# Adding the norms' epsilon on VectorE, and moving GpSimd's two weight splits behind the second norm

### What does this kernel compute?

```python
def layer_norm(x, gain, bias):
    xf = x.astype(jnp.float32)
    mu = jnp.mean(xf, axis=-1, keepdims=True)
    xc = xf - mu
    var = jnp.mean(jnp.square(xc), axis=-1, keepdims=True)
    return (xc * lax.rsqrt(var + LN_EPS) * gain + bias).astype(x.dtype)

for i in range(DEPTH):
    mix = retention_mixer(...) if i % N_MIXERS == 0 else swa_mixer(...)
    x = layer_norm(DEEPNORM_ALPHA * x + mix, ln_gain[i, 0], ln_bias[i, 0])
    ffn = hier_moe(x, ...)
    x = layer_norm(DEEPNORM_ALPHA * x + ffn, ln_gain[i, 1], ln_bias[i, 1])
```

### What was edited?

Epsilon is added by VectorE right behind the aggregate, in the group norms and the four norms; VectorE waits for its aggregate first, and not for the addition. GpSimd does the power alone. GpSimd's two low parts, which stood ahead of the second norm in its program, stand behind the powers of both of its tiles.

```diff
-                    nc.vector.bn_aggr(mean_var[:, t, :], stats[:, t, 0, :]).then_inc(gn_stats, 1)
+                    then(nc.vector.bn_aggr(mean_var[:, t, :], stats[:, t, 0, :]))
+                    ts(var_eps[:, t:t + 1], mean_var[:, t, 1:2], LN_EPS, None, ALU.add).then_inc(gn_stats, 1)
...
-                    nc.vector.bn_aggr(mean_var[:, t, :], stats[:, t, :, :].rearrange("p a b -> p (a b)"))\
-                        .then_inc(ln_stats, 1)
-
-                    dve.wait_ge(ln_stats, 2 * n + t + 1)
+                    then(nc.vector.bn_aggr(mean_var[:, t, :], stats[:, t, :, :].rearrange("p a b -> p (a b)")))
+                    ts(var_eps[:, t:t + 1], mean_var[:, t, 1:2], LN_EPS, None, ALU.add).then_inc(ln_stats, 1)
...
             def inverse_std(t):
 
-                nc.gpsimd.tensor_scalar(var_eps[:, t:t + 1], mean_var[:, t, 1:2], LN_EPS, None, ALU.add)\
-                    .then_inc(pool_const, 1)
-                count[0] += 1
-                pool.wait_ge(pool_const, count[0])
                 return nc.gpsimd.tensor_tensor(rstd[:, t:t + 1], var_eps[:, t:t + 1], minus_half[:, :],
                                                ALU.pow)
...
-            def layer_norm(n):
+            def layer_norm(n, before_rows=None):
                 for t in range(TT):
                     pool.wait_ge(ln_stats, 2 * n + t + 1)
                     if n == 0:
                         pool.wait_ge(y_ready, 2 * HR)
                     inverse_std(t).then_inc(ln_rstd, 1)
+                if before_rows is not None:
+                    before_rows()
                 if n < 3:
...
             layer_norm(0)
-            for p in range(FIRST_BY_POOL):
-                pool.wait_ge(swa_w_high, p + 1)
-                nc.gpsimd.tensor_tensor(swa_w_parts[:, p, 1, :], swa_piece(p),
-                                        swa_w_parts[:, p, 0, :].bitcast(F32), ALU.subtract)\
-                    .then_inc(swa_w_low_pool, 1)
-            layer_norm(1)
+
+            def first_low_parts():
+                for p in range(FIRST_BY_POOL):
+                    pool.wait_ge(swa_w_high, p + 1)
+                    nc.gpsimd.tensor_tensor(swa_w_parts[:, p, 1, :], swa_piece(p),
+                                            swa_w_parts[:, p, 0, :].bitcast(F32), ALU.subtract)\
+                        .then_inc(swa_w_low_pool, 1)
+
+            layer_norm(1, first_low_parts)
```

More of the change, by code:

```diff
@@ L1450, in _ @@
             pool.wait_ge(pool_const, 1)
-            count = [1]
             def inverse_std(t):
-                nc.gpsimd.tensor_scalar(var_eps[:, t:t + 1], mean_var[:, t, 1:2], LN_EPS, None, ALU.add)\
-                    .then_inc(pool_const, 1)
-                count[0] += 1
-                pool.wait_ge(pool_const, count[0])
                 return nc.gpsimd.tensor_tensor(rstd[:, t:t + 1], var_eps[:, t:t + 1], minus_half[:, :],
```

### What did one profiled run look like?

The page is one execution under the profiler, slowest core; times in us unless marked ns, Lnnn a source line. Parts: engine busy times, 40 slices in busy tenths (PEclk is TensorE's granted clock), DMA queues, the critical chain, the costliest instruction groups (busy, mean ns, idle before and its releaser), DMA issues.

```text
span 648.3 us, 7090 instructions
## 1 busy us (share of the span) xinstructions
PE 564.0 (87%) x2756; PEld 385.8 (60%) x2756; DVE 288.4 (44%) x479; ACT 188.5 (29%) x309; POOL 37.0 (6%) x49
## 2 busy tenths in 40 slices
PE   3989999999999569999999579676966999999980
PEld 3979797897788557453433278563855753533430
DVE  5836566485555751122212466656366212212126
ACT  4445353444343231211001223452213121111010
POOL 0000000000000200000000411300011000000002
PEclk9999999999999758999999969856895899999996
DMA  8996455454355513998999975300321359899911
GB/s 322 417 419 222 138 188 180 144 177 148 130 195 205 244 47 130 371 424 329 424 420 420 423 307 188 104 27 1 95 101 65 119 207 421 349 401 420 424 61 65
DMA packets 22498, 153.48 MB, mean 237 GB/s; under 512 B 3008, under 2 KB 3392, under 8 KB 4416
## 3 DMA queue, kind: packets, MB, share of 16 engines
q1 hardware_dynamic: 20880, 146.14, 58.2%
q0 software_dynamic: 576, 4.19, 1.7%
q10 hardware_dynamic: 1008, 2.69, 1.1%
HBM read 151.97 MB, written 1.05 MB: 236 GB/s over the span
## 4 chain that ended last, share of the span: by engine, by line
PE 81%; DVE 8%; issue 4%; POOL 4%; ACT 2%; DMA 1%; DVEq 0%; POOLq 0%; SPq 0%; ACTq 0%
PE ps L585 17%; PE ps L475 14%; PE ps L607 9%; PE ps L456 8%; PE ps L527 6%; PE ps L647 6%; PE ps L619 4%; PE ps L804 4%; PE ps L557 2%; PE ps L543 1%; PE ps L763 1%; POOL swa_work L1494 1%; POOL var_eps L1455 1%; PE ps L733 1%; PE ps L663 1%
## 5 line engine op out<-in xcount | busy, mean ns | idle before, releaser
L1047 DVE TENSOR_TENSOR ret_parts<-ring_low,ret_parts 128x1024 fp32r<-128x1024 f32 x64 | 78.2, 1224 | 74.1 <-ACT ret_parts L866 73.9
L585 PE MATMUL ps<-ring_low,moe_work 128*64 128x512 f32 x400 | 100.2, 594 | 3.3 <-issue 1.7
L866 ACT ACTIVATE ret_parts<-ring_low 128x1024 fp32r<-128x1024 f32 x64 | 67.8, 1059 | 100.4 <-PE ps L475 59.4
L475 PE MATMUL ps<-ret_parts 128*128 128x512 f32 x384 | 90.1, 394 | 1.7 <-issue 1.7
L475 PEld LDWEIGHTS ps<-ret_parts 128*128 128x128 f32 x384 | 71.8, 188 | 18.1 <-issue 3.6
L585 PEld LDWEIGHTS ps<-ring_low,moe_work 128*64 128x64 f32 x400 | 32.0, 137 | 56.7 <-issue 56.4
L1300 DVE TENSOR_TENSOR moe_parts<-ps,moe_parts 128x512 fp32r<-128x512 f32 x32 | 20.6, 685 | 86.7 <-ACT moe_parts L971 86.7
L456 PE MATMUL ps<-ret_parts 128*128 128x256 f32 x384 | 49.4, 293 | 10.2 <-DVE ret_parts L1047 10.2
L971 ACT ACTIVATE moe_parts<-ps 128x512 fp32r<-128x512 f32 x32 | 17.4, 594 | 137.4 <-PE ps L607 137.4
L456 PEld LDWEIGHTS ps<-ret_parts 128*128 128x128 f32 x384 | 48.8, 201 | 10.3 <-DVE ret_parts L1047 10.2
L607 PE MATMUL ps<-ring_low,moe_work 128*64 128x512 f32 x176 | 43.8, 598 | 1.8 <-DVE moe_work L1292 1.8
(11 more groups left out here) (168 smaller groups left out, 594.0 us busy)
## 6 DMA issues: line engine op xcount, KB each, us to landing
ring_low<-in_w_moe_in SPq DMA_DIRECT2D x50, 1024.0 KB, 8.4
ring_low<-in_w_ret_in SPq DMA_DIRECT2D x23, 1024.0 KB, 9.7
ring_low<-in_w_moe_out SPq DMA_DIRECT2D x22, 1024.0 KB, 10.4
ring_high<-in_w_moe_in SPq DMA_DIRECT2D x14, 1024.0 KB, 9.1
ring_high<-in_w_moe_out SPq DMA_DIRECT2D x10, 1024.0 KB, 8.0
ring_low<-in_w_ret_out SPq DMA_DIRECT2D x8, 1024.0 KB, 4.8
ln_rows<-in_ln_rows POOLq DMA_DIRECT2D x4, 1024.0 KB, 6.0
ring_low<-in_w_swa_in SPq DMA_DIRECT2D x3, 1024.0 KB, 15.9
```

Of the source, the lines that this page charges most:

```text
L475: last = mm(ps[:, (2 * j + t) % 3, :], xT_parts[:, a, 2 * i + k, t * P:(t + 1) * P], w[:, b, k, :], start=(i == 0 and k == 0 and n == 0), ...
L585: last = mm(ps[e * SLOTS:(e + 1) * SLOTS, 4 + i % 2, :], xsT[:, half * KT // 2 + k, (2 * i + e) * SLOTS:(2 * i + e + 1) * SLOTS], w[e][:, ...
L866: af(w_parts[:, p % SPLIT_BUFS, 0, :], ring_low[:, u % RET_RING, p % 2 * PIECE:(p % 2 + 1) * PIECE], ACT.Copy).then_inc(w_high, 1)
L1047: tt(w_parts[:, b, 1, :], ring_low[:, u % RET_RING, p % 2 * PIECE:(p % 2 + 1) * PIECE], w_parts[:, b, 0, :].bitcast(F32), ALU.subtract).th ...
```

### How long did it take before?

| what | value |
|---|---|
| time, median of 3 runs (lowest to highest) | 648.19 us (647.15 to 649.61) |
| the profiled execution's span | 648.3 us |
| TensorE matmul / VectorE / ScalarE / GpSimd busy | 564.0 / 288.4 / 188.5 / 37.0 us |
| share of the chain that ended last: TensorE / VectorE / GpSimd | 81% / 8% / 4% |
| epsilon on GpSimd (L1455), power (L1459), 16 each | 12.3 us, 9.1 us |
| low parts on GpSimd (L1483), 2 | 4.7 us, 2390 ns each |
| second norm, tile 0: aggregate of the statistics (L1169) | starts at 370.25 us, takes 0.21 us |
| first norm, tile 1: epsilon on GpSimd and its power end; TensorE's transposes of tile 1 begin | 221.21 us; 223.16 us |

### What did the forecast say?

TensorE sets the kernel's end, idling behind VectorE and GpSimd in each norm. Terms -0.9 + 2.4 = +1.5 us, less some weight for VectorE getting in first, gave 649.4 us, between 647.4 and 651.8 us.

### What happened to the run time?

Run time stayed within half a per cent, up by 0.24%.

The changed kernel took 650.61 us, median of 20 executions (648.49 to 651.78), against 648.89 us for the kernel before, measured beside it 20 times (646.98 to 649.98). The ratio is 1.0024, with a 95% interval of 1.0014 to 1.0034: 0.9 to 2.2 us slower. The profiled execution of the changed kernel has a span of 649.0 us.

A forecast was written before the change was run, and what follows sets the result against it.

The forecast's parts named there:

- milder case: VectorE gets in ahead of GpSimd's low parts in the second norm; TensorE then waits about 1 us for piece 0.
- The gain from the epsilon: Epsilon moved from GpSimd to VectorE in the four norms: 0.15 us gained in each of six tiles, 0.9 us in all.
- The mechanism: VectorE's L1175, reading two SBUF operands, holds GpSimd's epsilon (1.31 us) before and will hold the power after.
- the tail behind it: Power ends 0.45 to 0.57 us behind L1175, against 0.74 before; VectorE's addition pushes L1175 back about 0.1 us.
- The count of six: Tiles whose chain counts in full: both in the second and fourth norm, only tile 0 in the first and third.
- The low parts gain nothing by moving: Ahead of the second norm they ended at 370.56 us, when GpSimd would have begun anyway: no gain.
- The loss: L1180 of the second norm's tile 1 probably waits for one low part, 2.37 us, delaying transposes and all of attention.
- strongest way to the slower side: Both low parts run ahead of L1180 and TensorE's idle time lowers its clock: about 652.5 us; slower overall 0.10.
- The second low part free under the first weight piece's products: GpSimd's second low part, behind the second norm's powers, runs under piece 0 and costs nothing.

### Why was the prediction right?

The forecast was 649.4 us from 648.19 us, no change that matters, as the sum of a gain of 0.9 us and a loss of 2.4 us, with some weight for a milder case (VectorE gets in ahead of the low parts); the kernel came out at 650.61 us against 648.89 us. It was right in direction and in the kind of reason: a small gain from the epsilon, and a larger loss because GpSimd's low parts delay VectorE's last pass. Both terms were too small: the gain measured 1.5 us by the stages and 2.5 us by the medians, the loss 4.2 us. That the forecast change (1.2 us) still came near the measured one (1.7 us) is luck, since the errors offset each other.

**The main cause.** The kernel became slower because GpSimd's two low parts, placed behind the second norm's powers, run against VectorE's last pass over tile 1, and each of the pass's two halves waits for one of them. The pass (multiply by the inverse deviation, add the bias, in two halves of 512 columns) took 5.59 us and not 1.41, and TensorE, which waits for each half to transpose it, starts the attention's products 15.13 us after the norm's first statistics and not 11.46. With the low parts alone moved, the kernel took 652.81 us against 649.00 us (ratio 1.0070, interval 1.0046 to 1.0093) with the pass at 5.51 us; with the epsilon alone moved it took 646.52 us (ratio 0.9961) with the pass at 1.41 us. With both moved, but GpSimd made to wait until the pass was done, it took 648.36 us.

**The gain from the epsilon: forecast 0.15 us in each of six tiles, 0.9 us.** The mechanism was right. VectorE's subtraction of the mean has two inputs in SBUF and held what GpSimd did beside it: before, the epsilon (1.31 us, and 0.22 us in the group norms), and now the power (1.52 us, and 0.56 us in the group norms). Mis-sized was the tail behind it: the power ended 0.40 us behind the subtraction, and the forecast had 0.45 to 0.57 us (0.74 before). Less the 0.08 us by which the new addition pushes the subtraction back, that is 0.26 us a tile: from the first statistics to the first transposes of tile 0 in the second norm it was 4.50 us before and is 4.25 us after. Six tiles make 1.5 us. The count of six held: in the first norm TensorE's transposes of tile 1 began at 223.16 us before and at 223.18 us after, with nothing gained, and in the fourth norm both tiles together took 10.12 us before and 9.60 us after, to the end of the last pass. The kernel with the epsilon alone was faster by 1.5 to 3.6 us by its interval. Whether there is more than 1.5 us behind it isn't settled: in its profile the granted clock was up by 504 us, in that of the kernel before not until 507 us, with the third norm starting at 479.1 us in both, and one profile of each can't tell an effect from chance.

**The low parts gain nothing by moving.** Right. In the kernel with the epsilon alone they stand in their old place, and GpSimd still sat idle for 0.22 us ahead of the first power.

**The loss: forecast 2.4 us, one low part.** This is the term that was mis-sized most. The forecast let VectorE wait for the first low part and then run both halves. In the trace it ran one half, and then GpSimd's second low part, already waiting, took the next turn: the pass grew by 4.18 us. The forecast named the case that both low parts cost VectorE as its strongest way to the slower side, at 652.5 us, with a lower TensorE clock; that the two low parts and the two halves would alternate was not in it. What showed this was the pass written as a single instruction: it took 3.32 us, waited for one low part only, and the kernel took 648.86 us. Against the kernel with the epsilon alone the changed kernel lost 0.0063 of the time by the two ratios, 4.1 us, so by these ratios nearly all of the 4.18 us reached the end. The lower clock of that case showed no price: from TensorE's first attention product to GpSimd's first rotation step it was 10.48 us before and is 10.22 us after, and to the third norm's first statistics 98.67 and 98.08 us.

**The second low part free under the first weight piece's products.** Wrong in the changed kernel, where it held the second half of the pass. It isn't free behind the pass either: where GpSimd waited for the pass to end, TensorE waited 1.15 us for its first piece (the forecast had about 1 us for a case in which VectorE gets in first), and GpSimd's second low part held VectorE's next low part, 3.27 us in place of 1.22.

**VectorE and GpSimd in SBUF.** The Trainium skill, GPSIMD Engine Reference, section Key points, says that GpSimd shares its SBUF interfaces with VectorE and that they contend where VectorE's instruction has two SBUF inputs. The traces agree: the pass over `z` and `ln_rows`, both in SBUF, grew from 1.41 to 5.59 us beside the low parts, while a subtraction with one input in PSUM kept its 0.65 us.

### What carries over to other kernels?

When work is moved on GpSimd to free a chain, look at what VectorE does in the stretch that it moves to: a VectorE instruction with both inputs in SBUF and a GpSimd instruction run one after the other here, and a start ahead by a tenth of a microsecond (0.13 us) was enough to come first. Count the cost in turns, not in busy time: each VectorE instruction may wait for one whole GpSimd instruction, so a pass cut into two halves waited for two low parts. And a long duration of a tiny GpSimd instruction (1.31 us for 128x1, which took 0.22 us in the group norms) is a sign of a hold by the neighbour: taking it off GpSimd saves only what is left behind the hold, 0.26 us here and not 1.31.

### What did the runs show of the hardware?

**Turns by instruction.** VectorE's hold by GpSimd and GpSimd's by VectorE alternated in the changed kernel: 2.38 us low part, 0.55 us half, 2.25 us low part, 0.55 us half. The halves end 0.55 us behind a low part though one takes 0.70 us alone, so a part of an instruction's time (its start, it seems) isn't held.

**The same matmuls at two clocks.** The span of the profiled execution grew by 0.7 us only, while the medians differ by 1.7 us. One place accounts for 1.5 us: the 32 products of L647 in the second mixture took 5.57 us before and 4.07 us after. The windows of that stretch, before and then after (busy time and count of TensorE matmul, weight load, VectorE, ScalarE, GpSimd; granted clock; DMA):

```profile
515.00:518.00 3.00, 3.00 (x26) 3.00 (x26) 0.75 (x3) 0.50 (x2) 0.00 (x0) 0.93 0.98 415
518.00:522.00 4.00, 4.00 (x22) 3.67 (x22) 1.13 (x3) 1.40 (x4) 0.00 (x0) 0.63 0.30 125
```

```profile
517.00:520.00 3.00, 3.00 (x28) 3.00 (x28) 0.33 (x2) 0.38 (x1) 0.00 (x0) 1.00 0.89 371
520.00:524.00 4.00, 4.00 (x30) 3.14 (x31) 1.70 (x4) 2.33 (x4) 0.00 (x0) 1.00 0.51 217
```

TensorE is busy throughout in both, yet before it was granted 0.63 of the clock in the second window, most of it at the lower level (1.2 GHz), and after it had 2.4 GHz in both. The dip is no peculiarity of the kernel before: in the profiles of the four other kernels the same 32 products took 5.35 to 5.56 us, and only that of the changed kernel lacks it. Whether the change kept the dip away or chance did, one profile of each kernel can't tell. Executions of one kernel spread over 3 us, and a change worth 2 us has to be read from stretches of the timeline and from the medians, not from two spans. The Trainium skill, TensorE: Matmul & The Clock Gate, Part 1, says that the clock follows how busy TensorE has been recently. After the waits of the third norm the trace of the kernel before agrees with it: the mean granted clock was 0.50 from 492 to 505 us, with TensorE busy for 7.4 of 13 us, and 1.00 from 510 to 515 us, with TensorE busy throughout. What made the clock dip at 518 us, behind full work, stays open; in all six profiles TensorE ran the 32 products of L663 right ahead of those of L647.
